# Stacking the two kinds of keys in a chunked recurrence, so that sums run over 128 rows

### What does this kernel compute?

```python
def wkv7_scan(state0, r, w, k, v, a_vec, b_vec, reverse):
    def step(S, inp):
        r_t, w_t, k_t, v_t, a_t, b_t = inp
        sa = jnp.einsum('bhij,bhj->bhi', S, a_t)
        S = (S * w_t[:, :, None, :] + sa[..., None] * b_t[:, :, None, :]
             + v_t[..., None] * k_t[:, :, None, :])
        return S, jnp.einsum('bhij,bhj->bhi', S, r_t)
    s_fin, ys = lax.scan(step, state0, xs, reverse=reverse)
...
y_c, states_c = rwkv_scans(r_c, v_c, dirs_c, (zero, zero))   # 256 context tokens
y_l, _ = rwkv_scans(r_l, v_l, dirs_l, states_c)              # 512 tokens
```

### Which lines change?

The replaced keys `bt` and the scaled keys `kt` become one buffer `kb`, in which each direction's two kinds lie side by side. One gram of 128 output rows replaces the separate reading grams of both. The turned keys `kbr` and the values stacked above the replaced values, `vu`, have 128 rows each, and the state and the outputs are each summed over 128 rows, with 64 matmuls of a step becoming 32. The key grams keep only the removing half, as 64 x 64. The removing and reading vectors `ar` have one copy in place of two, so the readings of step n+1 are written after `y_from_state` of step n, ahead of the masks. The values are copied in two halves, and so are the replaced values. Guards for the first step become semaphores that start above zero.

```diff
-            if n:
-                pe.wait_ge(*self.at("y_added", n - 1))
-            turn(0, w.kt)
-            pe.wait_ge(*self.at("masked", n, 2))
-            key_grams(n).then_inc(self.sem("more_grams"), 1)
+            wait("y_added", n, -1)
+            turn(0, w.kb, 4)
+            wait("masked", n, 2)
+            wait("read", n)
+            key_grams()
+            read_grams(0).then_inc(self.sem("more_grams"), 1)
...
+        def key_grams():
+            for c in range(4):
+                for e, d in corners:
+                    last = t.matmul(psum[64 * (1 - d):64 * (1 - d) + 64, 2 + e, c * 64:c * 64 + 64], self.key(w.kb, c, d, e),
+                                    self.removing(w.ar, c, d, e), start=True, stop=True)
+            return last
+
+        def read_grams(d):
+            first, off = self.READ_GRAMS[d]
+            for c in range(4):
+                for e in (0, 1):
+                    at = off + c * 64
+                    last = t.matmul(psum[:, first + e, at:at + 64], self.stacked(w.kb, c, d, e), self.reading(w.ar, c, d, e),
                                     start=True, stop=True)
             return last
...
-            y_from_keys()
-            if n + 1 < self.STEPS:
-                pe.wait_ge(*self.at("masked", n + 1, 1))
+            if more:
+                turned_gram().then_inc(self.sem("grams"), 1)
+                wait("masked", n, 4)
+            for d in (0, 1):
+                wait("u_copied", n, d)
+                for c in range(4):
+                    for e in (0, 1):
+                        last = t.matmul(s_of(c, e, d), w.kbr[:, (2 * c + d) * P + e * 64:(2 * c + d) * P + e * 64 + 64],
+                                        self.column(w.vu[d], c, e), start=(c == 0), stop=(c == 3))
+            last.then_inc(self.sem("state_summed"), 1)
+            wait("w_summed", n, 3)
             for c in range(4):
-                for e, d in corners:
-                    t.matmul(s_of(c, e, d), self.token_rows(w.kr, c, e, d), self.token_rows(w.vr, c, e, d), start=(c == 0), stop=False)
-            pe.wait_ge(*self.at("u_copied", n))
-            for c in range(4):
-                for e, d in corners:
-                    last = t.matmul(s_of(c, e, d), self.token_rows(w.br, c, e, d), self.plain(w.uv, c, e, d), start=False, stop=(c == 3))
-            last.then_inc(self.sem("state_summed"), 1)
-            for c in range(4):
-                for e, d in corners:
-                    last = t.matmul(y_of(c, e, d), self.plain(w.uv, c, e, d), self.plain(w.rbt, c, e, d), start=False, stop=(c == 3))
+                for d in (0, 1):
+                    for e in (0, 1):
+                        last = t.matmul(y_of(c, e, d), self.column(w.vu[d], c, e), self.column(w.read[d], c, e), start=False,
+                                        stop=(c == 3))
             last.then_inc(self.sem("outputs"), 1)
...
@@ scalar
-            s.activation(self.two(w.uv), self.by_rows(6), ACT.Copy).then_inc(self.sem("u_copied"), 1)
+            for d in (0, 1):
+                rows = slice(64 * d, 64 * d + 64)
+                s.activation(self.two(w.vu[d])[rows], self.by_rows(6)[rows], ACT.Copy).then_inc(self.sem("u_copied"), 1)
...
@@ vector
                 if lv in (1, 2) and more:
                     if lv == 1:
                         dve.wait_ge(*self.at("exps", n + 1))
+                        dve.wait_ge(*self.at("w_summed", n, 0))
                     removal(n + 1, lv - 1)
-                    reading(n + 1, lv - 1)
                 if lv == 3 and more:
                     replacement(n + 1)
             if more:
+                dve.wait_ge(*self.at("w_summed", n, 3))
+                reading(n + 1, 0)
+                reading(n + 1, 1)
+                dve.drain().then_inc(self.sem("read"), 1)
                 low(n + 1)
                 new_keys(n + 1)
                 up(n + 1)
...
@@ the buffers
-        w.ar = [self.rstd[:, 2 * i:2 * i + 2, :].rearrange("p a b -> p (a b)") for i in (0, 1)]
+        w.ar = self.rstd[:, 0:2, :].rearrange("p a b -> p (a b)")
```

More of the change, by code:

```diff
@@ L2041, in __init__ @@
         sums = 2 * self.LEVELS - 1
-        for name, per in (("exps", 1), ("keyed", 1), ("keys_scaled", 1), ("new_keys", 1), ("factors", 1), ("more_factors", 1),
+        for name, per in (("exps", 1), ("keyed", 1), ("read", 1), ("keys_scaled", 1), ("new_keys", 1), ("factors", 1), ("more_factors", 1),
                           ("key_totals", 1), ("grams", 3), ("tokens", 3), ("token_rows", 3), ("more_grams", 1), ("last_grams", 1),
@@ L2045, in __init__ @@
                           ("level_half", self.LEVELS), ("level_half_copied", self.LEVELS), ("level_summed", sums),
-                          ("level_added", sums), ("w_summed", 4), ("w_copied", 1), ("u_summed", 1), ("u_copied", 1),
+                          ("level_added", sums), ("w_summed", 4), ("w_copied", 1), ("u_summed", 1), ("u_copied", 2),
                           ("state_summed", 1), ("outputs", 1), ("state", 2), ("y_added", 1)):
@@ L2098, in quads @@
         return x.rearrange("p (c d t) -> p c d t", c=4, d=2)
-    GRAMS = ((4, 0), (4, 256), (0, 0))
+    GRAMS = ((4, 0), (4, 256))
     TURNED_GRAM = (2, 0)
+    KEY_GRAM = (2, 0)
+    READ_GRAMS = ((2, 256), (0, 0))
     @staticmethod
@@ L2111, in both, with replacing, key, stacked @@
     @staticmethod
-    def both(x, c, d, e):
-        return x[64 * e:64 * e + 64, (2 * c + d) * P:(2 * c + d) * P + P]
-    @staticmethod
     def written(x, i):
         return x.rearrange("p (c d k t) -> p c d k t", c=4, d=2, k=2)[:, :, :, i, :]
-    def key_grams(self, i):
-        return self.kern.psum[:, 2:4, :].rearrange("p e (b k t) -> p b e k t", b=4, k=2)[:, :, :, i, :]
+    @staticmethod
+    def replacing(x, c, d, e):
+        return x[64 * e:64 * e + 64, (4 * c + 3 * d) * 64:(4 * c + 3 * d) * 64 + 64]
+    @staticmethod
+    def key(x, c, d, e):
+        return x[64 * e:64 * e + 64, (4 * c + 1 + d) * 64:(4 * c + 1 + d) * 64 + 64]
+    @staticmethod
+    def stacked(x, c, d, e):
+        return x[64 * e:64 * e + 64, (4 * c + 2 * d) * 64:(4 * c + 2 * d) * 64 + P]
+    @staticmethod
+    def parts(x):
+        return x.rearrange("p (c q t) -> p c q t", c=4, q=4)
+    @staticmethod
+    def opposite(x, c, e, d):
+        return x[64 * (1 - d):64 * (1 - d) + 64, c * P + e * 64:c * P + e * 64 + 64]
+    @staticmethod
+    def column(x, c, e):
+        return x[:, c * P + e * 64:c * P + e * 64 + 64]
     def by_head(self, first, off):
@@ L2148, in bank_of, with gram @@
             return psum[64 * out:64 * out + 64, first + r, at:at + 64]
[L2150 to L2153, removed]
+        def gram(i):
             first, off = self.GRAMS[i]
@@ L2157, in gram, with turned_gram @@
                     at = off + c // 2 * P + self.home(c, d) * 64
-                    last = t.matmul(psum[64 * d:64 * d + 64, first + e, at:at + 64], lhs(left, c, d, e), rhs(right, c, d, e),
+                    pair = self.replacing(w.kb, c, d, e), self.removing(w.ar, c, d, e)
+                    last = t.matmul(psum[64 * d:64 * d + 64, first + e, at:at + 64], pair[i], pair[1 - i], start=True, stop=True)
+            return last
[4 more added lines that the diff above has]
+                                    self.removing(w.ar, c, d, e), start=True, stop=True)
+            return last
+        def read_grams(d):
[4 more added lines that the diff above has]
+                    last = t.matmul(psum[:, first + e, at:at + 64], self.stacked(w.kb, c, d, e), self.reading(w.ar, c, d, e),
                                     start=True, stop=True)
             return last
-        def key_grams(n):
-            for c in range(4):
-                for e, d in corners:
[L2165 to L2170, removed]
+        def turned_gram():
             first, off = self.TURNED_GRAM
@@ L2174, in turned_gram, with turn, first_grams, wait @@
                     r, at = 64 * self.home(c, d), off + c // 2 * P + d * 64
-                    last = t.matmul(psum[r:r + 64, first + e, at:at + 64], self.by_dim(w.bt, c, d, e),
-                                    self.removing(w.ar[n % 2], c, d, e), start=True, stop=True)
+                    last = t.matmul(psum[r:r + 64, first + e, at:at + 64], self.replacing(w.kb, c, d, e),
+                                    self.removing(w.ar, c, d, e), start=True, stop=True)
             return last
-        def turn(bank, x):
+        def turn(bank, x, first=0):
             for c in range(4):
-                last = t.transpose(psum[:, bank, c * P:(c + 1) * P], x[:, c * P:(c + 1) * P], ident)
+                at = (first + c) * P
+                last = t.transpose(psum[:, bank, c * P:(c + 1) * P], x[:, at:at + P], ident)
             last.then_inc(self.sem("tokens"), 1)
-        def step(n):
+        def first_grams(n, ahead):
+            wait("factors", n, ahead)
+            gram(0).then_inc(self.sem("grams"), 1)
+            gram(1).then_inc(self.sem("grams"), 1)
```

(119 more changed lines are left out.)

11 lines of the change are left out of this document (4 added, 7 removed).

### What does the profiler show before the change?

One profiled execution on the slowest core, in us unless ns is written; L12 is line 12 of the kernel. 1 busy time (PEld: TensorE's weight loads), 2 busy tenths in 40 slices (PEclk: granted clock), 3 DMA queues, 4 the chain that ended last, 5 costly groups with the idle time before them and its releaser, 6 DMA issues.

```text
span 2876.2 us, 55088 instructions
## 1 busy us (share of the span) xinstructions
PE 2509.8 (87%) x23264; PEld 1943.9 (68%) x23264; DVE 1649.7 (57%) x2360; ACT 1216.8 (42%) x1740; POOL 423.3 (15%) x412
## 2 busy tenths in 40 slices
PE   6979889999978779997888888899987889988996
PEld 5745567777867436785777756777866656767774
DVE  3655535554442274435666663588975355548896
ACT  2423333222231216425333323278864247446784
POOL 1010000000010020002445401122220030012221
PEclk9978989999999779999999988999998989999997
DMA  4247822222211000100000031189963100027995
GB/s 175 89 156 270 327 90 101 88 89 100 88 63 42 24 0 1 78 16 5 5 4 5 5 147 50 66 352 380 355 255 156 70 1 1 18 77 279 353 342 205
DMA packets 63958, 354.42 MB, mean 123 GB/s; under 512 B 15329, under 2 KB 15345, under 8 KB 27248
## 3 DMA queue, kind: packets, MB, share of 16 engines
q1 hardware_dynamic: 41792, 292.60, 27.0%
q0 software_dynamic: 21936, 58.50, 5.5%
HBM read 344.91 MB, written 36.70 MB: 133 GB/s over the span
## 4 chain that ended last, share of the span: by engine, by line
PE 72%; DVE 8%; ACT 5%; issue 4%; PEld 3%; DVEq 3%; DMA 3%; POOL 1%; ACTq 1%; PEldq 0%; POOLq 0%
PE psum L642 13%; PE psum L436 12%; PE psum L3248 9%; PE psum L3270 4%; PE psum L1187 4%; PE psum L1827 3%; PE psum L1206 3%; PE psum L1197 3%; PE psum L2859 2%; PEld psum L436 2%; PE psum L2214 2%; PE psum L1733 2%; DMA weight_slots<-in_weights 1%; PE psum L1045 1%; PE psum L2193 1%
## 5 line engine op out<-in xcount | busy, mean ns | idle before, releaser
L436 PE MATMUL psum<-arena_r 128*128 128x512 f32 (+1 forms) x976 | 312.5, 361 | 4.3 <-DVE weight_slots_r L462 4.2
L642 PE MATMUL psum<-arena_r 128*128 128x512 f32 x704 | 250.8, 397 | 10.8 <-issue 4.0
L436 PE MATMUL psum<-arena_r,weight_slots_r 128*128 128x512 f32 (+1 forms) x696 | 249.1, 358 | 0.0
L457 ACT ACTIVATE arena_r<-weight_slots 128x1024 fp32r<-128x1024 f32 x73 | 76.4, 1058 | 334.1 <-PE psum L436 251.0
L642 PE MATMUL psum<-arena_r,weight_slots_r 128*128 128x512 f32 x528 | 209.1, 396 | 0.0
L436 PEld LDWEIGHTS psum<-arena_r 128*128 128x128 f32 x976 | 179.2, 190 | 35.7 <-issue 4.3
L436 PE MATMUL psum<-h_t_r,arena_r 128*128 128x512 f32 (+1 forms) x528 | 192.3, 364 | 0.0
L3202 DVE TENSOR_TENSOR weight_slots_r<-weight_slots,arena_r 128x2048 fp32r<-128x2048 f32 x78 | 177.6, 2289 | 18.5 <-ACT arena_r L3197 18.0
L3202 DVE TENSOR_TENSOR weight_slots_r<-weight_slots,h_t_r 128x2048 fp32r<-128x2048 f32 x72 | 163.9, 2290 | 20.8 <-ACT h_t_r L3197 19.9
L642 PEld LDWEIGHTS psum<-arena_r 128*128 128x128 f32 x704 | 133.8, 190 | 45.6 <-issue 13.6
L1271 DVE TENSOR_REDUCE stat<-psum 128x1 f32<-128x768 f32 (+1 forms) x112 | 98.7, 882 | 107.4 <-PE psum L1187 107.2
(11 more groups left out here) (469 smaller groups left out, 5567.7 us busy)
## 6 DMA issues: line engine op xcount, KB each, us to landing
weight_slots<-in_weights SPq DMA_DIRECT2D x277, 1024.0 KB, 6.8
arena<-y_rows POOLq DMA_DIRECT2D x20, 512.0 KB, 7.9
h_rows<-arena POOLq DMA_DIRECT2D x10, 512.0 KB, 3.0
x_keep<-x_t POOLq DMA_DIRECT2D x1, 3072.0 KB, 9.0
x_t<-x_keep POOLq DMA_DIRECT2D x2, 1536.0 KB, 8.9
x_t<-in_x POOLq DMA_DIRECT2D x1, 2048.0 KB, 9.7
out_x<-x_t SPq DMA_DIRECT2D x1, 2048.0 KB, 7.2
arena<-in_toe POOLq DMA_DIRECT2D x1, 1792.0 KB, 7.2
```

Of the source, the lines that this page charges most:

```text
L436: last = self.nc.tensor.matmul(self.bank(n), w[:, kt, :], self.operand(part, kt, a, b), start=(i == 0), stop=(i == len(passes) - 1))
L642: last = nc.tensor.matmul(bank, w(p, k), x(q, k), start=(k == j == 0), stop=(k == n - 1 and j == 2))
```

### What were the times without the change?

| what | us |
|---|---|
| median of three executions | 2883.89 |
| lowest, highest | 2872.55, 2887.42 |
| the profiled execution's own time | 2878.02 |
| its span | 2876.2 |
| TensorE matmuls busy, whole span | 2509.8 (87%) |
| VectorE busy, whole span | 1649.7 (57%) |
| 1345 to 1670 us (the recurrence and its edges): TensorE | 259.15 |
| the same: its weight loads | 233.83 |
| the same: VectorE | 197.47 |
| the same: GpSimd | 155.60 |
| the same: ScalarE | 103.83 |
| copy of the replaced values, first and last start | 1376.1, 1658.8 |

### What happened to the run time?

New time over old: 0.9964, so close to no change.

| | before | after |
|---|---|---|
| median of eleven executions, us | 2878.11 | 2865.71 |
| lowest to highest, us | 2870.42 to 2887.42 | 2861.71 to 2874.16 |
| span of the profiled execution, us | 2876.2 | 2859.9 |
| copy of the replaced values, first to last start, us | 1376.1 to 1658.8 | 1375.8 to 1648.4 |
| one step, us (that stretch / 11) | 25.70 | 24.78 |

The ratio of the times is 0.9964, with a 95% interval of 0.9948 to 0.998: 0.36% faster, some 10.4 us. Twelve steps at 0.92 us less are 11 us, so the gain is in the recurrence.

What follows compares the result with a forecast made beforehand. The prediction took the recurrence, about 308 us, as bound by TensorE and the chain from step to step. Gains of 0.6 us in the tail and 0.5 us in the levels, 12 times, made 13 us: 2871 us, range 2850 to 2890.

Steps and rivals of the forecast that it cites:

- The gaps are the instruction stream: In a step's tail, TensorE's 0.71 and 1.60 us with nothing to wait for were read as outrunning its instruction stream.
- a gap of 1.60 us: In one step's tail TensorE stood 1.60 us with nothing to wait for; little of it was forecast to be won.
- up to 1.9 us a step of stream: 128 of about 1,750 instructions fewer a step, all in the tail, at 1,750 in 25.7 us: up to 1.9 us.
- The two column halves run side by side: State and output sums: 32 records of 128 rows on two halves take about as long as two 0.78 us sums.
- The threat of 2905 us: Rival: column halves not side by side, each sum 1 us more, late readings, near 2905 us; slower by over 0.5%: 0.15.
- The grams keep their column count: Grams in the recurrence: column count unchanged by the change, with array time hardly moving; no gain or loss counted.
- The late readings take the tail's gain back: Two readings, 0.74 us each, move into the tail; their 1.48 us just fits VectorE's 1.4 us idle, so little is won.
- 0.6 us won in the tail: Net gain counted in each step's tail, from fewer instructions less VectorE's late readings: 0.6 us, 12 times.
- 0.5 us a step won in the levels: In the levels, two VectorE operations fewer help where the chain runs through them: 0.5 us a step, 12 times.
- the forecast of 13 us: Whole gain forecast for the recurrence: 0.6 us in the tail and 0.5 us in the levels, 12 times.

### Why was the prediction right in its size and not in all its steps?

The time fell by 0.36%, from 2878.1 to 2865.7 us, where 2871 us had been forecast from a median of 2883.9. **The main cause is that TensorE has 128 instructions fewer in the tail of every step (the part between the last level of a step and the first of the next) and so waits less for the next block of its instruction stream.** The time in which it stood on the chain with nothing that it waited for was 4.1 us a step before and 2.2 us after. With the state and output sums alone put back to twice as many matmuls over 64 rows, it rose to 3.3 us, the step went from 24.8 to 26.1 us and the kernel to 2883.4 us. The two sums took 2.1 us of the chain in a step over 64 rows and 2.2 us over 128, so their array time is not the reason.

- **The gaps are the instruction stream: right.** The instruction queue moved 75 blocks of 16 KB in eleven steps before and 70 after, never closer than 3.3 us together. Gaps over 0.3 us came to 3.4 us a step before and 1.5 us after, which is the whole fall. All 38 of them before, all 23 after and all 33 with the sums over 64 rows lie a whole multiple of 256 TensorE instructions apart, and each ended 1.2 to 1.6 us after a block had landed. With the reading grams split into 64 instructions more a step, such time rose to 3.0 us a step as well, with 39 of 40 gaps at a border. The Trainium skill, in "Runtime: NRT & Kernel Launch", section "Instruction fetch mechanics", describes a refill in 16 KiB blocks of 256 instructions, and the trace agrees with that. It calls the cost of crossing a block mostly hidden, and here the trace differs: 3.4 us of a 25.7 us step were not hidden. The forecast had the mechanism and undersized it, with little of a gap of 1.60 us to be won and up to 1.9 us a step of stream: the fall was 1.9 us, 1.4 us of it in the tail.
- **The two column halves run side by side: right.** A state sum of 32 records over 128 rows takes 1.08 to 1.21 us and an output sum 0.93 to 0.96 us, 29 to 38 ns a record, against 0.47 us for the fastest sums of 32 records over 64 rows in quadrants. Two such sums became one, at nearly the same array time. The threat of 2905 us, by which each sum takes 1 us more, did not come.
- **"The grams keep their column count", so array time hardly moves: wrong.** A reading gram of 64 rows and 128 output columns, 16 records, takes 1.04 us, 65 ns a record. That is about twice what a 128 x 64 record takes, and so looks like tiles that run one after the other, though neighbours lie in different row halves; why is not shown. Split into 64 x 64 tiles, the same work was 32 records, and both grams together fell from 2.1 to 0.5 us of the chain per step. The second one had been under ScalarE's 0.6 us copy before, and at 1.04 us it no longer fits. All grams together went from 2.1 to 3.7 us of the chain per step, and that is the 1.6 us by which TensorE's work on the chain grew. The Trainium skill, in "TensorEngine Tiling (Array Packing)", section "Available Configurations", lists 64x128 as two tiles, and under "Key Properties" has different tiles able to execute in parallel; for these float32 matmuls the pace shows no gain from that.
- **The late readings take the tail's gain back: wrong.** VectorE's 1.48 us did use up its idle time before the state addition (16.8 us in all before, 4.6 us after). But all output sums now follow the state sums, and the addition of 0.69 us runs under them and off the chain. With the readings back in the levels the tail was only 0.2 us shorter, 8.9 against 9.1 us. The forecast of 0.6 us won in the tail was met (9.7 to 9.1 us), but from other terms: 1.4 us less of standing with nothing to wait for, and 0.6 us more of grams.
- **0.5 us a step won in the levels: wrong.** The levels went from 15.8 to 15.7 us, which is within their spread. With the readings put back in the levels and two copies of the factors, the kernel took 2866.9 us and the step 24.7 us. The place of the readings is worth nothing that can be measured.

So it is luck in part that the forecast of 13 us came near the measured 10.4 to 12.4 us: two errors offset each other. The stream gave 1.9 us a step where the forecast's 0.6 us in the tail let it keep little, and the wide grams, which it had at nothing, took 1.6 us. Waits for VectorE and ScalarE, 0.4 and 0.3 us a step less on the chain, make up the rest. With the sums over 64 rows, the rest of the change made the kernel 0.24% slower than before (interval 0.03% to 0.44%); how that splits between the wide grams, the extra copies and the new order is not shown.

### What carries over to other kernels?

Where TensorE does small matmuls, count its instructions beside its array time. If the chain shows time in which it waits for nothing, see whether these gaps lie 256 instructions apart. If they do, fewer and larger instructions are worth more than the busy rows say, above all in a dense stretch, and a split that saves array time can lose it again in instructions. Before wider tiles are used, take the time of a group from a trace for each shape: here a sum over 128 x 64 tiles took 0.93 to 1.21 us where two over quadrants had taken about 0.94 us, and 64 x 128 tiles took 2.1 us where 64 x 64 tiles left 0.5 us on the chain. A change of order on an engine is worth nothing when another engine ends the chain a moment later.

### What did the runs show of the hardware that was not expected?

- TensorE stood still at the borders of blocks of 256 instructions. It went on 1.2 to 1.6 us after the block had landed, blocks never came closer than 3.3 us together, and no block's transfer began more than 263 instructions ahead of its own first one (eleven steps of the kernel after; 234 in the kernel before).
- A 64 x 128 float32 tile on 64 columns took 65 ns a record (1.04 us for 16). 64 x 64 tiles in four quadrants took 15 to 29 ns, by group (0.47, 0.62 or 0.92 us for 32 records); what sets apart the slower groups is not shown.
- Satisfied waits are not free: 24 of them, 12 instructions in the trace, held TensorE for about 1.3 us (0.106 us each), 0.5 to 0.7 us beyond the 0.61 us that they were meant to fill.
- The copy in halves of 64 partitions takes ScalarE 0.59 us each, as long as the whole of 128 partitions at 0.60 us, so a split by rows doubled its time.
